# Stick-breaking attention turned round: queries on rows, suffix sums by a reverse scan on VectorE

**Profiler page.** The page is one execution under the profiler, slowest core; times in us unless marked ns, Lnnn a source line. Parts: engine busy times, 40 slices in busy tenths (PEclk is TensorE's granted clock), DMA queues, the critical chain, the costliest instruction groups (busy, mean ns, idle before and its releaser), DMA issues.

```text
span 272.3 us, 3944 instructions; the slowest of 8 cores (269.9 to 272.3 us)
## 1 busy us (share of the span) xinstructions
PE 263.1 (97%) x1484; PEld 221.5 (81%) x1484; DVE 177.3 (65%) x247; ACT 167.3 (61%) x241; POOL 24.9 (9%) x42
## 2 busy tenths in 40 slices
PE   8799999999999999999999999999999999999991
PEld 3588888779999999999879747778888888888881
DVE  3456910647853106458973565898999797978974
ACT  3456677955402037055556676669989697797852
POOL 6000000002010013131232310000000000000000
PEclk9799999999999999999999999999999999999997
DMA  6799999929912000000799999069999999999702
GB/s 184 181 294 302 326 308 259 328 91 273 364 58 77 2 0 0 2 0 0 223 287 326 340 320 348 16 202 283 355 295 335 327 343 335 332 331 320 253 1 77
DMA packets 17363, 59.20 MB, mean 217 GB/s; under 512 B 2352, under 2 KB 2864, under 8 KB 17344
## 3 DMA queue, kind: packets, MB, share of 16 engines
q1 hardware_dynamic: 17200, 58.74, 67.3%
q10 hardware_dynamic: 144, 0.20, 0.2%
HBM read 58.41 MB, written 0.52 MB: 216 GB/s over the span
## 4 chain that ended last, share of the span: by engine, by line
PE 88%; DVE 5%; DMA 2%; issue 1%; ACT 1%; SPq 0%; DVEq 0%; ACTq 0%
PE psum L1173 19%; PE psum L1324 16%; PE psum L1358 14%; PE psum L1071 14%; PE psum L1267 3%; PE psum L1158 3%; PE psum L1093 2%; DMA x_raw<-xt 2%; PE psum L1218 2%; PE psum L1119 2%; PE psum L1204 2%; PE psum L1250 2%; PE psum L1235 2%; PE psum L1103 1%; PE psum L1335 1%
## 5 line engine op out<-in xcount | busy, mean ns | idle before, releaser
L777 DVE TENSOR_TENSOR rc_lo<-raw,rc_hi 128x1024 fp32r<-128x1024 f32 x49 | 57.0, 1221 | 7.0 <-ACT rc_hi L580 6.9
L1173 PE MATMUL psum<-xt_hl,rb_hi 128*128 128x320 f32 (+2 forms) x224 | 51.1, 316 | 0.2 <-DVE k_tail L859 0.2
L777 DVE TENSOR_TENSOR rb_lo<-raw,rb_hi 128x1024 fp32r<-128x1024 f32 x33 | 39.4, 1221 | 15.5 <-ACT rb_hi L580 15.2
L580 ACT ACTIVATE rc_hi<-raw 128x1024 fp32r<-128x1024 f32 x49 | 48.3, 1048 | 0.0
L580 ACT ACTIVATE rb_hi<-raw 128x1024 fp32r<-128x1024 f32 x33 | 33.7, 1052 | 9.3 <-PE psum L1173 7.5
L1173 PEld LDWEIGHTS psum<-xt_hl,rb_hi 128*128 128x128 f32 x224 | 37.9, 188 | 0.5 <-issue 0.4
L1173 PE MATMUL psum<-xt_hl,rb_lo 128*128 128x320 f32 (+2 forms) x112 | 35.3, 315 | 0.0
L1071 PE MATMUL psum<-wv_hi,xt_hl 128*128 128x512 f32 x112 | 34.9, 391 | 0.0
L1071 PEld LDWEIGHTS psum<-wv_hi,xt_hl 128*128 128x128 f32 x112 | 21.0, 188 | 4.5
L1071 PE MATMUL psum<-wv_lo,xt_hl 128*128 128x512 f32 x56 | 21.8, 389 | 0.0
L684 ACT ACTIVATE a_buf<-psum 128x384 f32<-128x384 f32 (+5 forms) x14 | 7.1, 506 | 23.0 <-PE psum L1235 16.9
(11 more groups left out here) (208 smaller groups left out, 493.4 us busy)
## 6 DMA issues: line engine op xcount, KB each, us to landing
raw<-w_all SPq DMA_DIRECT2D x91, 512.0 KB, 12.2
row<-x_rows SPq DMA_DIRECT2D x9, 512.0 KB, 8.1
x_raw<-xt SPq DMA_DIRECT2D x6, 520.0 KB, 10.9
x_raw<-xt SPq DMA_DIRECT2D x2, 256.0 KB, 5.7
x_tok<-x_rows SPq DMA_DIRECT2D x1, 512.0 KB, 13.5
g_final_b<-g_final SPq DMA_DIRECT2D x1, 512.0 KB, 9.5
head<-head SPq DMA_DIRECT2D x1, 396.0 KB, 3.2
x_raw<-xt SPq DMA_DIRECT2D x1, 264.0 KB, 5.1
```

The source lines that it names most:

```text
L580: nc.scalar.activation(parts(n)[0], raw[raw_slot(n)][:], ACT.Copy).then_inc(hi_done, 1)
L777: nc.vector.tensor_tensor(lo, raw[raw_slot(n)][:], hi.bitcast(F32), ALU.subtract).then_inc(lo_done, 1)
L1173: ins = nc.tensor.matmul(dst, w, x, start=(k == 0 and i == 0), stop=(k == KT - 1 and i == len(passes) - 1))
```

**Timings so far.**

| what | value |
|---|---|
| time, median of 3 runs | 272.02 us (271.92 to 272.25) |
| profiled execution: its own time, span of its slowest core | 274.02 us, 272.3 us |
| TensorE busy | 263.1 us, 97% |
| VectorE, ScalarE, GpSimd busy | 177.3, 167.3, 24.9 us |
| chain that ended last, share of TensorE | 88% |
| first logits, last product of the output projection | 99.8 us, 174.7 us |

**Task.**

```python
u = rms_norm(h, g_mix) @ w_in
c_b, c_c, c_x, p_in, q, k, v = jnp.split(u, SPLITS, axis=-1)
y_conv = c_b * causal_dwconv(c_c * c_x, w_conv)
y_pool = multiscale_pool(p_in, w_pool, pool_scale)        # windows 2, 4, 8, 16
# attention, 8 heads of 64:
z = einsum("bhqd,bhkd->bhqk", q, k) * scale
log_keep = where(mask, log_sigmoid(-z), 0)                # -softplus(z)
between = cumsum(log_keep, axis=3, reverse=True) - log_keep
a = where(mask, exp(log_sigmoid(z) + between), 0)
y_attn = einsum("bhqk,bhkd->bhqd", a, v)
h = h + concat([y_conv, y_pool, y_attn]) @ w_out
h = h + square(relu(rms_norm(h, g_mlp) @ w_up)) @ w_down
return rms_norm(h, g_final)[:, N_META:]
```

**Modification.** Queries go on the partitions and keys on the columns. A head pair has two halves of its 256 query rows (2 heads x 16 tokens x 8 blocks): h = 1 needs 1040 keys, h = 0 only 528. Logits are whole f32 on f32 keys (`k_f`); there is no split of keys or queries any more. The softplus is summed backwards along the keys by `tensor_tensor_scan` on VectorE, subtracted from the logits, and the result is turned in blocks of 128 x 128 by TensorE (`turn`) before the exponential and `weigh`. The two groups of two pairs become four periods of one pair each; logits, turns and weighings stand at fixed steps of the projection. GpSimd's running total and its splitting of keys are gone.

```diff
-    UNIT_ATTN = UNITS.index(("k", 2, 0))
+    UNIT_ATTN = UNITS.index(("k", 1, 0))
+    PERIOD = 3 * KT
+    CONV_STEPS = PERIOD * (PAIRS - 1)
+    LOGITS_AT = {PERIOD * p + 2: p for p in range(PAIRS)}
+    TURN_AT = {PERIOD * p + 14: (p, 1) ...} | {PERIOD * p + 18: (p, 0) ...}
+    TURN_AT |= {CONV_STEPS + 26: (PAIRS - 1, 1), CONV_STEPS + 34: (PAIRS - 1, 0)}
+    WEIGH_AT = {PERIOD * p + 21: (p, 1) ...} | {PERIOD * p + 25: (p, 0) ...}
+    WEIGH_AT |= {CONV_STEPS + 40: (PAIRS - 1, 1), CONV_STEPS + 48: (PAIRS - 1, 0)}
...
+            def between(p, h):                                  # VectorE
+                for i, cuts in enumerate(Z_PIECES[h]):
+                    n, (c0, w) = piece_rank(p, h, i), span_of(h, cuts)
+                    z, v = z_of(h, cuts), piece_of(sp[h], h, cuts)
+                    dve.wait_ge(ln_made, n)
+                    nc.vector.scalar_tensor_tensor(v, z, 0.0, v, ALU.max, ALU.add).then_inc(sp_made, 1)
+                    dve.wait_ge(sp_made, n)
+                    back = slice(c0 + w - 1, c0 - 1 if c0 else None, -1)
+                    nc.vector.tensor_tensor_scan(c_sum[h][:, back], ones[:, 0:1].broadcast_to([P, w]), sp[h][:, back],
+                                                 c_sum[h][:, c0 + w:c0 + w + 1] if i else 0.0, ALU.mult, ALU.add).then_inc(c_made, 1)
+                    dve.wait_ge(c_made, n)
+                    nc.vector.tensor_tensor(v, z, piece_of(c_sum[h], h, cuts), ALU.subtract).then_inc(w_made, 1)
...
+            for u in range(UNIT_CONV, len(UNITS)):              # VectorE, last pair
+                kind, j = UNITS[u]
+                if u == UNIT_CONV:
+                    between(PAIRS - 1, 1)
+                if u == UNIT_CONV + 2:
+                    between(PAIRS - 1, 0)
+                save_mixer(u)
...
+            def turn(p, h):                                     # TensorE
+                pe.wait_ge(w_made, 3 * p + (2 if h else 3))
+                for b in range(4 * (h + 1)):
+                    nc.tensor.transpose(psum[:, Z_BANK[h] + b // 4, b % 4 * P:(b % 4 + 1) * P], sp[h][:, keys(b)], ident[:])
+                nc.tensor.transpose(psum[:, Z_BANK[h] + h + 1, 0:P], sp[h][:, 0:P], ident[:]).then_inc(w_turned, 1)
...
-            def suffix_sums(t):
...
+            for i in range(len(STEPS) + 1):
+                if i in LOGITS_AT:
+                    logits(LOGITS_AT[i], 1)
+                    logits(LOGITS_AT[i], 0)
+                if i in TURN_AT:
+                    turn(*TURN_AT[i])
+                if i in WEIGH_AT:
+                    weigh(*WEIGH_AT[i])
+                if i < len(STEPS):
+                    project(*STEPS[i])
```

More of the change, by code:

```diff
@@ L70 @@
 WV_STEP = ATTN + LP % (LINE // 4)
-WHOLE_KEYS = 3
-K_SPLIT = N_META + P * WHOLE_KEYS
-Q_WHOLE = PW - 2 * OWN * WHOLE_KEYS
+Z_CUTS = ([(0, 264), (264, 264)], [(0, 352), (352, 352), (704, 336)])
+Z_PIECES = ([(0, 2)], [(2, 3), (0, 2)])
+HALF_KEYS = tuple(N_META + P * (NB // 2) * (h + 1) for h in range(2))
 HEAD_X = 272
@@ L153, in trunk @@
     o = AR
[L154 to L161, removed]
+    sp = [at(f"sp{h}", [P, HALF_KEYS[h]], F32, o + (0, 2112)[h]) for h in range(2)]
+    c_sum = [at(f"c_sum{h}", [P, HALF_KEYS[h]], F32, o + (6272, 8384)[h]) for h in range(2)]
+    a_buf = [at(f"a_buf{h}", [P, (NB // 2) * (h + 1) * P], F32, o + (12544, 14592)[h]) for h in range(2)]
+    a_meta = [at(f"a_meta{h}", [P, P], F32, o + (18688, 19200)[h]) for h in range(2)]
+    q_tok = at("q_tok", [P, ATTN], F32, o + 14592)
+    x_tok = at("x_tok", [P, D], F32, o + 20480)
     ht_hi = at("ht_hi", [P, KT, P], F32R, o)
@@ L197, in trunk @@
     raw = [at(f"raw{i}", [P, CW], F32, RAW + i * 4096) for i in range(4)]
-    raw += [at(f"raw{i}", [P, CW], F32, KR + (i - 4) * 4096) for i in range(4, 7)]
-    raw += [at(f"raw{i}", [P, CW], F32, KR + 2 * KHALF + (i - 7) * 4096) for i in range(7, 11)]
+    raw += [at(f"raw{i}", [P, CW], F32, KR + (i - 4) * 4096) for i in range(4, 8)]
+    raw += [at(f"raw{i}", [P, CW], F32, UPPER + (i - 8) * 4096) for i in range(8, 11)]
     EXTRA = region(3 * CW * 4)
@@ L203, in trunk, with whole, home, ring_turn @@
     raw += [at(f"raw{15 + i}", [P, CW], F32, XT + i * HI_LO + HI_LO // 2) for i in range(RING_C)]
-    ring_deep = ring_c + [ring_b[n % RING_B] for n in range(OUT_AT, DEEP_AT)]
+    def whole(n):
+        return n == POOL_AT or CONV_AT <= n < OUT_AT
+    HALVED = [n for n in range(Q_AT, DEEP_AT) if not whole(n)]
+    def home(n):
+        return (HALVED.index(n) + 1) % RING_B
+    def ring_turn(n):
+        return HALVED[HALVED.index(n) - RING_B]
+    AHEAD_OF_UNITS = HALVED[:PAIRS + RING_B]
+    ring_deep = ring_c + [ring_b[home(n)] for n in range(OUT_AT, DEEP_AT)]
     RING_DEEP = len(ring_deep)
@@ L225, in trunk @@
     assert cursor[0] <= nc.sbuf_usable_end, (cursor[0], nc.sbuf_usable_end)
-    H_SPLITS = range(MLP_AT, MLP_AT + 6)
+    H_SPLITS = range(MLP_AT + 2, MLP_AT + 8)
+    IN_PLACE = 15
     RAW_AT = DEEP_AT + RING_C
-    RAW_RING = (11, 12, 13, 14, 0, 1, 2, 3)
-    RAW_DEEP = (4, 5, 6, 0, 1, 2, 3, 11, 12, 13, 14, 7, 8, 9, 10)
-    IN_PLACE = 15
+    AHEAD_AT = RAW_AT + 8
+    SLOT_OF = dict(zip([n for n in range(POOL_AT, DEEP_AT)] + [n for n in range(RAW_AT, AHEAD_AT)],
+                       (11, 12, 13, 14, 0, 1, 2, 3, 11, 12, 13, 14, 0, 1, 8) + (9, 10, 4, 0, 1, 5, 6, 8)))
+    RAW_DEEP = (7, 2, 3, 11, 12, 13, 14, 9, 10, 4, 0, 1, 5, 6, 8)
+    LOADS = list(range(Q_AT, DEEP_AT)) + [30, 31, 32, 33, 35, 34, 36] + list(range(DEEP_AT, RAW_AT)) + list(range(AHEAD_AT - 1, CHUNKS))
     def raw_slot(n):
@@ L271, in x_gain, with keys @@
         return head[:, HEAD_G + k:HEAD_G + k + 1]
[L274 to L283, removed]
+    HALVES = 2 * PAIRS
+    def keys(b):
+        return slice(N_META + P * b, N_META + P * (b + 1)) if b >= 0 else slice(0, N_META)
     def rows(b):
         return P if b >= 0 else N_META
-    def keys(b):
-        return slice(N_META + P * b, N_META + P * (b + 1)) if b >= 0 else slice(0, N_META)
@@ L291, in offset @@
[L291 to L308, removed]
@@ L326, in out_in, with nth @@
-    def out_in(s):
-        return [k for k, i in OUT_SLOTS.items() if i == s]
+    def nth(p, h):
+        return 2 * p + 1 - h
+    STEPS = [(u, k) for u in range(UNIT_ATTN, len(UNITS)) for k in range(KT)]
+    PERIOD = 3 * KT
+    CONV_STEPS = PERIOD * (PAIRS - 1)
+    LOGITS_AT = {PERIOD * p + 2: p for p in range(PAIRS)}
+    TURN_AT = {PERIOD * p + 14: (p, 1) for p in range(PAIRS - 1)} | {PERIOD * p + 18: (p, 0) for p in range(PAIRS - 1)}
+    TURN_AT |= {CONV_STEPS + 26: (PAIRS - 1, 1), CONV_STEPS + 34: (PAIRS - 1, 0)}
@@ L329, in chunk_unit @@
+    WEIGH_AT = {PERIOD * p + 21: (p, 1) for p in range(PAIRS - 1)} | {PERIOD * p + 25: (p, 0) for p in range(PAIRS - 1)}
+    WEIGH_AT |= {CONV_STEPS + 40: (PAIRS - 1, 1), CONV_STEPS + 48: (PAIRS - 1, 0)}
     def chunk_unit(u):
@@ L331, in chunk_unit, with own_width, splits_in @@
         return {"pool": POOL_AT, "k": K_AT}[kind] + i if kind in ("pool", "k") else CONV_AT + u - UNIT_CONV
[L333 to L337, removed]
+    def own_width(u):
+        return {("pool", 0): NEAR, ("pool", 1): HALO}.get(UNITS[u], OWN if UNITS[u][0] == "cb" else TAPPED)
     def last_unit(n):
         return max(u for u in range(len(UNITS)) if UNITS[u][0] != "map" and chunk_unit(u) == n)
[L342 to L346, removed]
     def splits_after(u):
[L349 to L357, removed]
+        return [n for n in HALVED if AHEAD_OF_UNITS[-1] < n < CONV_AT and last_unit(ring_turn(n)) == u]
+    OUT_SPLITS = {UNITS.index(("k", 1, 2)): (0,), UNITS.index(("k", 2, 2)): (1,), UNITS.index(("cc", 0)): (2, 3),
+                  UNITS.index(("cb", 0)): (4,), UNITS.index(("cc", 1)): (5,), UNITS.index(("cx", 1)): (6,), UNITS.index(("cb", 1)): (7, 8, 9)}
+    def splits_in(u):
+        return splits_after(u) + [OUT_AT + i for i in OUT_SPLITS.get(u, ())]
+    SPLITS = AHEAD_OF_UNITS + [n for u in range(UNIT_ATTN) for n in splits_after(u)]
+    SPLITS += [n for u in range(UNIT_ATTN, len(UNITS)) for n in splits_in(u)] + list(range(H_SPLITS[0], CHUNKS))
     assert sorted(SPLITS) == [n for n in range(Q_AT, CHUNKS) if not whole(n)]
@@ L361, in split_rank, with piece_rank, span_of, piece_of @@
         return SPLITS.index(n) + 1
+    def piece_rank(p, h, i):
+        return 3 * p + (i + 1 if h else 3)
+    def span_of(h, cuts):
+        c0, w = Z_CUTS[h][cuts[0]][0], sum(Z_CUTS[h][c][1] for c in range(*cuts))
+        return c0, w
+    def piece_of(view, h, cuts):
+        c0, w = span_of(h, cuts)
+        return view[:, c0:c0 + w].rearrange("p (c n) -> p c n", c=cuts[1] - cuts[0])
     def quarter(i):
@@ L476, in _ @@
                 load_row(i)
-            for n in range(Q_AT, CHUNKS):
+            for n in LOADS:
                 load_chunk(n)
@@ L564, in _ @@
-            add_later(0)
-            for s in range(SLOTS):
-                if s + 1 < SLOTS and (s + 1) % NT < NT - 1:
-                    add_later(s + 1)
```

(126 more changed lines are left out.)

431 lines of the change are left out of this document (94 added, 337 removed).

**Predicted.** TensorE was taken to bound the kernel, busy 104.5 of 105 us. About 6.5 us less work, partly returned as waits of 0.5 us for three pairs and 2 to 3 us for the last, gave 268.2 us, range 264.5 to 271.8.

**Outcome.** The edit cost 0.59% of the run time.

| | kernel before | changed kernel |
|---|---|---|
| time, median | 272.14 us (6 runs, 271.92 to 272.43) | 274.12 us (273.82 to 274.31 in the runs compared) |
| ratio | 1 | 1.0059, 95% interval 1.0036 to 1.0081 |
| profiled execution, span of its slowest core | 274.02 us, 272.3 us | 273.82 us, 272.0 us |
| TensorE, VectorE, GpSimd busy (slowest core) | 263.1, 177.3, 24.9 us | 258.3, 184.9, 10.1 us |
| first query product to first MLP product | 117.6 to 117.7 us on all cores | 117.9 to 118.1 us on seven cores, 119.5 us on core 0 |

The change made the kernel 0.6% slower.

A forecast was written before the change was run, and what follows sets the result against it.

The forecast's parts named there:

- TensorE has about 6.5 us less to do: TensorE where the change acts: removed suffix sums outweigh added turns, logits and weighing by about 6.5 us.
- Turns: TensorE's added turns of blocks: 56 at 0.11 us, 6.2 us more.
- Logits: TensorE's logits in whole f32 plus masks: from some 11.6 us to about 14 us, 2.4 more.
- The sums that left: Suffix sums removed from TensorE: put at 16 us.
- The sum itself: Whole kernel: less TensorE work, partly returned as waits, gives 268.2 us; faster was given 0.84.
- The sum for the slower kernel: Whole kernel with a dear scan: pairs wait 2 us or more, the last one 5, about 274 us.
- The first three pairs wait 0.5 us each: From logits to turn: softplus passes take 8 to 9 us, TensorE's other work about as much; some 0.5 us each.
- The last pair waits 2 to 3 us: Last pair: convolution steps are half as long and their first unit's save stands behind the large half; 2 to 3 us.
- What a wait does to the clock: Granted clock after TensorE's waits: the prediction states no effect and no size.
- Chunks loaded ahead bring nothing: MLP: TensorE's too, chunks loaded ahead only keep its weights coming; nothing expected.
- The strongest way to a slower kernel: VectorE's scan costs several times a plain pass, waits grow, time about 274 us; slower was given 0.11.

The follow-up runs named there:

- the first experiments: Four forms of the changed kernel on one chip: last key unit saved first 285.18 us, convolution saves between pieces 285.58, scan made plain product 284.72, both reorderings 283.63.

**Why the prediction was wrong.**

The forecast was 268.2 us; the kernel took 274.12 us beside 272.14 us before, 0.6% more by the ratio of the runs compared. Main cause: TensorE, which bounds the kernel here, waits 6.3 us for VectorE in places where it did not wait before, 2.0 us before the first logits and 4.3 us before three convolution steps under the last pair, because short saves that it needs stand behind longer work in VectorE's program. Those 6.3 us eat the 5.8 us of work that left it, and on some cores the clock falls to 1.2 GHz after the wait before the first logits, which costs them another 1.6 us. Shown by changing VectorE's order alone, with no instruction added or taken away: the stage from the first query product to the first MLP product fell from 118.0 to 113.8 us at a clock of 1.00, and on the chip where that was measured the kernel took 0.9868 of the time of the one before. On another chip the same form ran at a clock of 0.81 from 145 us on and took 1.0483 of it, for a reason that stays open.

- **TensorE has about 6.5 us less to do: right in kind, 0.7 us too much.** On core 2 the stage before took 117.6 us with 0.5 us of idle time, and the stage after took 118.0 us with 6.6 us, so TensorE's own work fell from 117.2 to 111.4 us, 5.8 less. Turns came to some 6 us as forecast. Logits came out cheaper than put, 12.5 us instead of 14. The sums that left were put too high: from start to start of TensorE's instructions their three lines had 14.8 us, not 16.
- **The sum itself: does not come out at the forecast.** 272.0 - 6.5 + 1.5 + 2 to 3 is 269.0 to 270.0 us, and no term accounts for the rest of the way to 268.2. The sum for the slower kernel, three waits of 2 us and one of 5, does not come to its 274 us either but to 276.5.
- **The first three pairs wait 0.5 us each, at their turns, for the softplus: wrong, both ways.** At their turns they wait for nothing at all. The 2.0 us are ahead of the first logits, a place that the forecast passed over: it looked at the chain from logits to turn, and not at what the first logits themselves need. The last key unit's save had 0.9 us of cover and needed 2.9, as a lo half and the hi half before it stood in front. Saved first, 1.8 us came back.
- **The last pair waits 2 to 3 us: right in kind, mis-sized.** The forecast saw the first unit's save behind the large half (2.3 us). It did not follow VectorE's program further, to the saves behind two lo halves (0.7 us) and behind the small half (1.3 us): 4.3 us in all. Together with the 2.0 us the waits are 6.3 us, where the forecast had 3.5 to 4.5. With the saves between the pieces of the softplus 2.5 us of the stage came back.
- **What a wait does to the clock: left out of the sum.** The forecast put this at nothing and gave no reason. With waits alone the stage was some 0.3 us longer than before. On cores whose granted clock fell to 0.50 after the wait before the first logits it took 119.5 to 119.7 us, and such a core sets the time: one of eight in the first profiled run, five of eight in the repeat of the same kernel on another chip.
- **Chunks loaded ahead bring nothing: wrong, but small.** The MLP waited for weights on three of eight cores of the kernel before (92.4 to 93.4 us instead of 91.8). After, all took 91.7 us. What that is worth in the kernel's time is not shown: the slowest core of the execution before was not one of the three.
- **The strongest way to a slower kernel, a scan of several times a plain pass: not what happened.** The scan takes 1.68 us where a pass takes 0.89, as allowed for. With a plain pass in its place, which leaves the sums out, 5.0 of the 6.3 us of waits stayed.

That a save waits behind unrelated work on VectorE is also what the Trainium skill says to expect: its page "PSUM — Partial Sum Buffer", section "Engine vs sequencer instructions", calls the queues of ScalarE, VectorE and GpSimd strictly first in, first out. The trace agrees: a save of 0.5 us whose product was done at 79.2 us started at 81.5.

**What to carry to other kernels.**

Work that is taken off the engine that sets the time is worth something only where that engine finds its next input ready; so read, for every place where it starts a new kind of work, the whole program order of the engine that hands it the input, down to the short saves that free its buffers. On an engine that works in order, put what another engine waits for ahead of what merely has to be done some time: here two reorderings on VectorE took 4.2 us out of the stage, and where the clock stayed at 1.00 they turned 0.6% slower into 1.3% faster. Where the slowest of eight cores counts, a wait of 2 us can cost more than itself (here 1.6 us more), since the clock fell after it on some of them. A fall of the clock in a stretch where the engine waits for another anyway costs nothing.

**What the runs showed that was not expected.**

The same wait on two cores of one execution led to a clock of 0.50 on one and 1.00 on the other. In the changed kernel 2 us of idle time before the logits were followed by 3 us at 0.50 on core 4 of the repeat, and that cost such cores 1.6 us. Of the three profiled runs with this wait outside the first experiments' chip (the changed kernel twice, and the form with the saves put between the pieces), 8 of 24 cores had that fall; of the three in which the last key unit was saved first and the wait was gone, none of 24. A fall of the same length behind the waits under the last pair made no core's stage longer.

A third level of the clock, 0.81, held on all eight cores of one chip from 145 us to the end in the profiled run with both reorderings made, and made the MLP 13.8 us longer; the other three runs there had mean clocks of 0.89 to 0.91 on every core. On another chip the same kernel ran at 1.00. On core 0 the clock fell in the 1.0 us wait under the last pair, at 145.1 us; the other chip's cores kept 1.00 through the same wait. On the chip of the first four experiments the level came and went in every trace, for the first time at 13 to 18 us. The Trainium skill has a limit of that size: its page "TensorE: Matmul & The Clock Gate", section "Part 1: The HAM clock gate (the "warmup" mystery)", says that a limiter of current takes a whole die to 13/16 of 2.4 GHz while several of its cores run dense matmuls. The ratio agrees, 0.81 on every core of both dies. That such work on all cores always brings it does not hold here, and the measurement decides: the kernel before ran its MLP, TensorE busy throughout, at 1.00 on all eight cores of the first chip, in 91.8 us and up. Why one chip holds this kernel down and the other does not stays open.
